# Dilated attention: the order of ScalarE's squares and rounding, and a GpSimd remainder in two parts

### Which function is being tuned?

```python
def dilated_attention_mixer(h, w_in, q_gain, k_gain, w_out, positions):
    bsz, seq, _ = h.shape
    qkv = (h @ w_in).reshape(bsz, seq, A_N_GROUPS, 3, A_HEADS, A_HEAD_DIM)
    outs, lses = [], []
    for g, (window, dilation) in enumerate(A_GROUPS):
        q = rope(rms_norm(qkv[:, :, g, 0], q_gain[g]), positions)
        k = rope(rms_norm(qkv[:, :, g, 1], k_gain[g]), positions)
        v = qkv[:, :, g, 2]
        o, lse = dilated_window_attention(q, k, v, window, dilation)
        ...
```

### What was edited?

On ScalarE the rounding of the next chunk moves in an odd head from ahead of the three readings of the head's bank (two squares and a copy) to behind them. On GpSimd the remainder of that chunk, four subtractions of 512 columns, is cut in two: two subtractions go ahead of the cosine product of the odd head, two behind it; only the second part signals TensorE. For heads of values, which have no cosine product, the two parts follow each other.

```diff
-        def chunk_lo(pool, c):
-            pool.wait_ge(sem("chunk_hi"), SPLIT.index(c) + 1)
-            for q in range(0, CHW, 512):
+        def chunk_lo(pool, c, part=None):
+            if part != 1:
+                pool.wait_ge(sem("chunk_hi"), SPLIT.index(c) + 1)
+            for q in range(CHW // 2 if part == 1 else 0, CHW // 2 if part == 0 else CHW, 512):
                 ins = pool.tensor_tensor(whalf(c, 1)[:, q:q + 512], ring[:, c % NSLOT, q:q + 512],
                                          whalf(c, 0)[:, q:q + 512].bitcast(F32), ALU.subtract)
-            ins.then_inc(sem("chunk_lo"), 1)
+            if part != 0:
+                ins.then_inc(sem("chunk_lo"), 1)
...
                     act.wait_ge(sem("chunk_done"), CH_DIL + h // 2 + 1)
                     if h == 1:
                         act.wait_ge(sem("dil_loaded"), 80)
-                    if h // 2 + 2 < 36:
-                        chunk_hi(act, CH_DIL + h // 2 + 2)
...
                     act.activation(DRAWS[n % 2], bank(5 + h % 2), ACT.Copy).then_inc(sem("dil_evac"), 1)
+                if j == 1 and h // 2 + 2 < 36:
+                    chunk_hi(act, CH_DIL + h // 2 + 2)
...
             for h in range(4 * NH):
                 n = dil_norm(h)
+                split_here = h % 2 == 1 and h // 2 + 2 < 36
+                if split_here:
+                    chunk_lo(pool, CH_DIL + h // 2 + 2, 0)
                 if n is not None:
                     pool.wait_ge(sem("dil_qn"), n + 1)
                     if n >= 1:
                         pool.wait_ge(sem("dil_out"), n)
                     pool.tensor_tensor(DCO, DQN, rope[:, 0, :], ALU.mult).then_inc(sem("dil_cos"), 1)
-                if h % 2 == 1 and h // 2 + 2 < 36:
-                    chunk_lo(pool, CH_DIL + h // 2 + 2)
+                if split_here:
+                    chunk_lo(pool, CH_DIL + h // 2 + 2, 1)
```

### What does the profiler show before the change?

The page is one execution under the profiler, slowest core; times in us unless marked ns, Lnnn a source line. Parts: engine busy times, 40 slices in busy tenths (PEclk is TensorE's granted clock), DMA queues, the critical chain, the costliest instruction groups (busy, mean ns, idle before and its releaser), DMA issues.

```text
span 3380.2 us, 44793 instructions
## 1 busy us (share of the span) xinstructions
PE 3266.7 (97%) x17252; PEld 2582.8 (76%) x17252; DVE 1600.6 (47%) x2234; ACT 1444.6 (43%) x1847; POOL 1405.2 (42%) x1068
## 2 busy tenths in 40 slices
PE   8999998999999999999899999999999998999999
PEld 5888886788666777667577888887888877688887
DVE  4555537456566666666544444555211232442121
ACT  4344445622345555555445555555222232442221
POOL 2322236545134444444344444424444542344443
PEclk9999999999999999999999999999999999999999
DMA  5211110255279999999633222232222211032222
GB/s 215 69 51 53 48 51 13 88 200 186 79 288 355 351 359 369 381 376 364 267 117 95 82 82 89 81 106 76 88 100 96 93 61 51 26 112 92 97 99 75
DMA packets 98533, 496.89 MB, mean 147 GB/s; under 512 B 22447, under 2 KB 22703, under 8 KB 49729
## 3 DMA queue, kind: packets, MB, share of 16 engines
q1 hardware_dynamic: 78480, 454.86, 37.5%
q0 software_dynamic: 19888, 39.73, 3.1%
HBM read 472.48 MB, written 40.89 MB: 152 GB/s over the span
## 4 chain that ended last, share of the span: by engine, by line
PE 43%; DVE 2%; ACT 2%; issue 2%; DMA 1%; POOL 1%; SPq 0%; ACTq 0%; POOLq 0%; DVEq 0%
PE ps L283 11%; PE ps L285 11%; PE ps L284 11%; PE ps L2674 1%; PE ps L2662 1%; PE ps L2644 1%; PE ps L2615 1%; PE ps L2617 1%; PE ps L2616 1%; DMA arena<-ys 1%; POOL ring_r L273 1%; PE ps L295 0%; PE ps L294 0%; PE ps L293 0%; DVE ps L2341 0%
## 5 line engine op out<-in xcount | busy, mean ns | idle before, releaser
L283 PE MATMUL ps<-arena_r,arena_r 128*128 128x512 f32 x2080 | 821.4, 395 | 9.4 <-DVE arena_r L3009 3.6
L273 POOL TENSOR_TENSOR ring_r<-ring,arena_r 128x512 fp32r<-128x512 f32 x400 | 555.8, 1421 | 635.6 <-ACT arena_r L268 635.6
L284 PE MATMUL ps<-arena_r,arena_r 128*128 128x512 f32 x2080 | 810.9, 390 | 0.0
L273 POOL TENSOR_TENSOR arena_r<-ring,arena_r 128x512 fp32r<-128x512 f32 x264 | 335.2, 1302 | 381.0 <-ACT arena_r L268 381.0
L268 ACT ACTIVATE arena_r<-ring 128x2048 fp32r<-128x2048 f32 x166 | 316.8, 1910 | 405.9 <-PE ps L285 329.9
L283 PEld LDWEIGHTS ps<-arena_r,arena_r 128*128 128x128 f32 x2080 | 391.1, 188 | 99.5 <-issue 10.9
L284 PEld LDWEIGHTS ps<-arena_r,arena_r 128*128 128x128 f32 x2080 | 391.3, 188 | 81.3 <-issue 1.9
L285 PE MATMUL ps<-arena_r,arena_r 128*128 128x512 f32 x1056 | 410.8, 389 | 0.0
L285 PE MATMUL ps<-arena_r,ring_r 128*128 128x512 f32 x1024 | 400.2, 391 | 0.0
L2213 DVE TENSOR_TENSOR arena_r<-arena,arena_r 128x2048 fp32r<-128x2048 f32 x132 | 299.2, 2288 | 15.0 <-ACT arena_r L2166 12.2
L2166 ACT ACTIVATE arena_r<-arena 128x2048 fp32r<-128x2048 f32 x132 | 247.8, 1909 | 33.6 <-DMA arena<-we_gu 23.4
(11 more groups left out here) (436 smaller groups left out, 5998.6 us busy)
## 6 DMA issues: line engine op xcount, KB each, us to landing
ring<-wstream SPq DMA_DIRECT2D x177, 1024.0 KB, 4.9
arena<-we_gu SPq DMA_DIRECT2D x132, 1024.0 KB, 8.8
arena<-we_down SPq DMA_DIRECT2D x66, 1024.0 KB, 6.9
arena<-arena SPq DMA_DIRECT2D x256, 64.0 KB, 2.0
arena<-ys SPq DMA_DIRECT2D x32, 512.0 KB, 8.9
arena<-wstream SPq DMA_DIRECT2D x24, 512.0 KB, 7.0
arena<-x_t SPq DMA_DIRECT2D x2, 2048.0 KB, 12.3
rope<-wstream SPq DMA_DIRECT2D x8, 512.0 KB, 8.7
```

The source lines that it names most:

```text
L273: ins = pool.tensor_tensor(whalf(c, 1)[:, q:q + 512], ring[:, c % NSLOT, q:q + 512], whalf(c, 0)[:, q:q + 512].bitcast(F32), ALU.subtract)
L283: pe.matmul(out, hi, rhs[0], start=start, stop=False)
L284: pe.matmul(out, hi, rhs[1], start=False, stop=False)
```

### What were the times without the change?

| what | value |
|---|---|
| median of 3 runs | 3384.61 us (3380.48 to 3384.84) |
| the profiled execution: its time is its span | 3380.2 us |
| TensorE busy (PE) | 3266.7 us, 97% |
| VectorE (DVE), ScalarE (ACT), GpSimd (POOL) busy | 1600.6, 1444.6, 1405.2 us |
| the stage of the change | 1690 to 2265 us of the span, PE busy 548.74 of 575.00 us |
| of it the heads projected alone | 1700 to 1834 us, PE busy 121.58 of 134.00 us |

### What happened to the run time?

Faster: a run takes 0.69% less time than it did.

The changed kernel takes 3361.71 us (median of 4 runs, 3359.91 to 3364.70) against 3382.80 us of before (4 runs, 3380.48 to 3384.84). The ratio is 0.9931, with a 95% interval from 0.9918 to 0.9945: 0.7% faster, about 21 us.

What follows compares the result with a forecast made beforehand. The prediction took TensorE to bound the kernel, with its idle time the thing to win. It summed 8 us from the squares and 4 us from the remainder to 12 us off: 3373 us, between 3366 and 3381.

Steps and rivals of the forecast that it cites:

- the sum: Whole stage: 8 us from the squares plus 4 us from the remainder, 12 us off, reaching the kernel's end.
- the squares: Sums of squares in odd heads: squares starting 1.9 us sooner remove nearly all 8.8 us of TensorE's waits; 8 us off.
- the remainder: First product of a chunk: GpSimd's remainder ends 1.5 to 2 us sooner, cutting 6.1 us of waits by 4 us.
- the block starts: First scores of each new block of eight attention pairs, heads 18, 36 and 54: passed over, no gain forecast.
- The counter-case: Normalised odd heads: cosine product held up 1.5 us, next squares delayed; 0.5 us in each of 24 gives back 12 us.

### Why was the prediction right in direction and wrong in size?

The main cause of the outcome: in this stage TensorE waited in three kinds of places, and the change takes most of all three away. Set against the kernel before, instruction by instruction, TensorE gets back 11.0 us at the 14 waits of the sums of squares, 6.0 us at the five waits of a chunk's first product for the remainder, and 3.6 us at the first scores of the three blocks of eight attention pairs. Some 2.6 us more are spread over the stage and were not traced to a cause. Up to rounding these are the 23.3 us that the stage is shorter; the kernel is 21 us faster.

The step that failed is the sum. It gave 8 us to the squares and 4 us to the remainder, and it put the block starts at nothing without a reason, though the same table of waits listed them. The mechanism of the two terms was right; all three sizes were too small.

- **The squares: 8 us forecast, 11.0 measured.** In an odd head ScalarE now squares before it rounds, and the matmuls of the sums of squares wait no more. The 8 us were read from the 8.8 us of idle time in the table, which is less than what TensorE loses. The table counts idle time from the modelled end of a matmul, 0.39 us after its start, while the next would have started 0.23 us after it: some 0.15 us more for each wait. With ScalarE's new order alone the same 14 places gave the same 11.0 us.
- **The remainder: 4 us forecast, 6.0 measured.** The prediction took 2 us off the 6.1 us of waits, because a faster TensorE asks sooner. It does: with the new order alone and the remainder made whole, these waits grew to 7.8 us, one of them to 3.5 us. Split, they shrank to 0.2 us. At the first odd head the remainder ended 12.2 us after ScalarE took up the head (1706.71 to 1718.89 us) instead of 14.4 us (1705.87 to 1720.24 us), 2.2 us sooner where 1.5 to 2 were expected; the mean over the 23 odd heads with queries or keys is 2.5 us.
- **The block starts: nothing forecast, 3.9 us measured** (3.6 us of it at the scores themselves). The first scores of a block wait for the last rotation and the last copy of values, 6.6 us in the table before. The split ends GpSimd's work before the rotation, so that its two operations take 0.69 us each instead of 1.76 and 1.64; the new order brings the copy forward by the 1.9 us of the rounding. At the second and third start the two together gave 4.8 us. With the split undone for the heads just ahead of these, 6.0 us were lost there, with the order undone 4.5 us: the later of rotation and copy decides.
- **The clock.** At the second block start, head 36, the wait shrank by 1.4 us and the gain was 3.2 us. The rest goes with TensorE's clock, 0.55 behind the wait of 1.96 us in the kernel before, 1.00 behind the wait of 0.54 us now. (The 1.00 given for the stage of the kernel before is a mean, which hides this.) At the first block start the changed kernel itself has the lower clock, 0.60 behind a wait of 1.95 us, and loses 0.8 us, while in the run with the split undone further on the same instructions waited 2.08 us, kept 1.00 and won 0.7 us. What the clock adds at a block start is in part luck.
- **The parts need each other.** The prediction priced only the two together, so this did not make its sum too small; but the second term could not be had without the first. With the new order alone the kernel took 3376.20 us against 3385.12, with the split alone 3385.12 us: 9 to 10 us, and nothing. With the order alone the waits for the remainder grow, and the rotation still holds up the scores. With the split alone the waits for the squares grow from 8.8 to 15.4 us: VectorE's low half of the squares then runs beside GpSimd, and three waits come out that a wait for the remainder had hidden.
- **The counter-case**, that the first half of the remainder holds up the cosine product by some 1.5 us. The delay was a third of that: the product starts 8.6 us after ScalarE takes up the head instead of 8.1 (means over the 23 heads; 8.0 with the new order alone). At the first odd head it is 8.0 instead of 6.7 us, but there it is 7.9 us with the new order alone too, so that delay is not the split's. The matmuls of the sums of squares did not wait for it.

Not settled: why equal waits lowered the clock in one place and not in another. In the kernel before it fell at head 36 and not at head 54, both behind 1.96 us, nor at head 18 behind 2.66 us.

### What carries over to other kernels?

When a table of waits names two releasers for the same stage, ask for each what TensorE would meet next if that wait were gone; the second wait may be the floor under the first, and only a change to both pays. Read the waits at the joints of a stage too, where a single release may want the ends of two engines, and look at when each ended: the table names one of them, and it need not be the last. A wait of two microseconds can cost more than itself where the clock falls behind it.

### What did the runs show of the hardware?

- GpSimd's subtractions slow VectorE's operations with two inputs in SBUF: 0.69 us alone, 1.64 to 1.76 us beside the remainder, while GpSimd itself took 5.46 us for four subtractions beside them against 2.55 us for two alone. The rotation's two operations took 95.3 us for 47 heads before and 73.3 us for 48 in the changed kernel. The Trainium skill, "GPSIMD Engine Reference", section "1. Specifications", says that the two engines share SBUF interfaces and contend when a VectorE instruction has two SBUF inputs; the trace agrees.
- TensorE's granted clock was at 0.55 just behind a wait of 1.96 us in one place and at 1.00 behind an equal wait in another. Each fall cost some 1.5 us on top of its wait, an estimate from the losses at heads 36 and 54. The Trainium skill, "TensorE: Matmul & The Clock Gate", section "What's actually happening", says that a gate sets one of two clocks by how busy the engine has been lately; the drop behind a wait agrees with that, and no run here shows why an equal wait was followed by none.
